# A mixture-of-experts block: the router tile by tile, scatters by pairs of experts, the last down product by column halves

## The edit

- Router: the transposes take the raw rows of `H`, the gain is multiplied into the router's weights once on GpSimd, and the row's 1/rms is multiplied into the logits. Transposes and logits of a tile lie between the output products of the next one.
- First gather: only its first half precedes the first expert's products; the second half lies after the first pair of slabs. A further small product collects each slot's affinity.
- Scatter: the affinity is applied when the down product is evicted, and the rows of two experts are scattered by one product of 128 rows instead of two of 64, during every second expert.
- Last expert: its down slabs hold 1024 rows of 512 columns each, in two transfers; each column half is multiplied, scattered, added, squared and multiplied by the final gain before the next. One root serves all four tiles, and ScalarE scales two of them.

```diff
...
+                if e == NE - 1:
+                    half, part = divmod(r - 8, 2)
+                    return (8, 512), [w[512 * b:512 * b + 512, 512 * half:512 * half + 512].rearrange("(p k) n -> p k n", p=P)
+                                      for b in (2 * part, 2 * part + 1)]
...
+                if n >= 12 * NE - 4:
+                    sp.dma_start(dst[:, 0:4, :], src[0]).then_inc(w_loaded[n % WRING], 16)
+                    sp.dma_start(dst[:, 4:8, :], src[1]).then_inc(last_loaded[n - 12 * NE + 4], 16)
...
+            pool.tensor_tensor(w_small, w_small, gain_u[3][:, :, None].broadcast_to([P, KT, NE]), ALU.mult).then_inc(router_scaled, 1)
...
+            pool.tensor_tensor(tile_rstd[:, 0:4], tile_mean[:, 0:4], minus_half.broadcast_to([P, 4]), ALU.pow).then_inc(last_root, 1)
...
+            def rows_turned(i):
+                pe.wait_ge(*drained(("out2", i, 1, 1)))
+                tile_transposes(("u", 3), i, H[:, i, :])
+
+            def router(i, ks):
+                if ks[0] == 0:
+                    tile_done(("u", 3), i)
...
+                bank = led.bank(("router", i))
+                for k in ks:
+                    mm = pe.matmul(bank[:, 0:NE], hnT[:, k, P * i:P * i + P], w_small[:, k, :], start=(k == 0), stop=(k == KT - 1))
+                if ks[-1] == KT - 1:
                     mm.then_inc(filled, 1)
@@ -1135,22 +1186,19 @@
...
             for i in range(1, TT):
-                for half in range(2):
-                    out_rows2(i, half)
-                if i >= 2:
-                    pre(3, i - 2, hn[:, i - 2, :])
-            pre(3, 2, hn[:, 2, :])
-            pre(3, 3, hn[:, 3, :])
-            for i in range(TT):
-                tile_done(("u", 3), i)
-            pe.wait_ge(router_loaded, 16)
-            pe.wait_ge(*led.freed(("router",)))
-            bank = led.bank(("router",))
-            for i in range(TT):
-                for k in range(KT):
-                    mm = pe.matmul(bank[:, NE * i:NE * i + NE], hnT[:, k, P * i:P * i + P], w_small[:, k, :],
-                                   start=(k == 0), stop=(k == KT - 1))
-            mm.then_inc(filled, 1)
+                out_rows2(i, 0)
+                rows_turned(i - 1)
+                if i < TT - 1:
+                    out_rows2(i, 1)
+                    router(i - 1, range(KT))
+                else:
+                    out_group2(i, 1, *out_groups[0])
+                    out_group2(i, 1, *out_groups[1])
+                    router(i - 1, range(0, 5))
+                    out_group2(i, 1, *out_groups[2])
+                    router(i - 1, range(5, KT))
+            rows_turned(TT - 1)
+            router(TT - 1, range(KT))
@@ -1176,33 +1224,52 @@
...
+            def gather_affinities(q):
+                bank = moe_bank(("affs", q))
+                for n in range(2):
+                    e = 2 * q + n
+                    for i in range(TT):
+                        for part in range(2):
+                            mm = pe.matmul(bank[64 * part:64 * part + 64, n:n + 1], ohp[:, i, CAP * n:CAP * n + CAP],
+                                           aff[:, NE * i + e:NE * i + e + 1], start=(i == 0), stop=(i == TT - 1))
+                mm.then_inc(moe_filled, 1)
...
+            def scatter(q, halves=(0, 1)):
+                pe.wait_ge(*moe.drained(("y", NE - 1, halves[0]) if q == PAIRS - 1 else ("y", 2 * q + 1)))
+                pe.wait_ge(*moe.drained(("where", q)))
                 for i in range(TT):
-                    for half in range(2):
-                        r = slice(64 * half, 64 * half + 64)
-                        bank = moe_bank(("add", e, i, half))
-                        pe.matmul(bank[:, :], ohT[r, P * i:P * i + P], yrow[r, :], start=True, stop=True
+                    for half in halves:
+                        bank = moe_bank(("add", q, i, half))
+                        pe.matmul(bank[:, :], ohT[:, P * i:P * i + P], yrow[:, 512 * half:512 * half + 512], start=True, stop=True
                                   ).then_inc(moe_filled, 1)
 
-            gather(0)
+            pe.wait_ge(picks_ready, 1)
+            gather_half(0, 0)
+            gather_affinities(0)
             for e in range(NE):
                 xe = xs[(e // 2) % 2]
                 if e % 2 == 0:
-                    pe.wait_ge(*moe.drained(("xs", e // 2, 1)))
+                    pe.wait_ge(*moe.drained(("xs", e // 2, 1 if e else 0)))
                 for kq in range(4):
+                    if e == 0 and kq == 1:
+                        gather_half(0, 1)
+                    if e == 0 and kq == 2:
+                        pe.wait_ge(*moe.drained(("xs", 0, 1)))
...
-                if e >= 1:
-                    scatter(e - 1)
-                bank = moe_bank(("where", e))
-                pe.matmul(bank[:, :], ident[0:NE, e:e + 1].broadcast_to([NE, P]), posT, start=True, stop=True
-                          ).then_inc(moe_filled, 1)
-                if e % 2 == 0 and e + 2 < NE:
-                    gather(e // 2 + 1)
+                if e % 2 == 0:
...
+                    if q + 1 < PAIRS:
+                        gather(q + 1)
...
+                if e == NE - 1:
+                    break
...
-            scatter(NE - 1)
+            for half in range(2):
+                bank = moe_bank(("y", NE - 1, half))
+                for b in range(4):
+                    part, late = divmod(b, 2)
+                    slab_ = 2 * half + part
+                    pe.wait_ge(*moe.drained(("hT", NE - 1, b)))
+                    if late:
+                        pe.wait_ge(last_loaded[slab_], 16)
+                    else:
+                        wd = expert_weights(12 * NE - 4 + slab_, 8, 512)
+                    for j in range(4):
+                        for c in range(2):
+                            mm = pe.matmul(bank[64 * c:64 * c + 64, 0:256], hT[:, 4 * b + j, :],
+                                           wd[:, 4 * late + j, 256 * c:256 * c + 256],
+                                           start=(b == 0 and j == 0), stop=(b == 3 and j == 3))
+                mm.then_inc(moe_filled, 1)
+                scatter(PAIRS - 1, (half,))
 
 
...
 
...
+                    act.wait_ge(moe_filled, moe.nth(("add", e // 2 - 1, TT - 1, 1)))
                 act.wait_ge(moe_filled, moe.nth(("y", e)))
-                act.activation(yrow, moe.bank(("y", e))[:, :], ACT.Identity).then_inc(moe_act, 1)
-            for i in range(TT):
-                h_squares(i, moe.drained(("add", NE - 1, i, 1)), rows_out[:, i, :])
+                act.wait_ge(*moe.drained(("affs", e // 2)))
+                slots = slice(64 * (e % 2), 64 * (e % 2) + 64)
+                for half in range(2):
+                    part = slice(64 * half, 64 * half + 64)
...
+                act.wait_ge(moe_filled, moe.nth(("y", NE - 1, half)))
+                for c in range(2):
+                    part, at = slice(64 * c, 64 * c + 64), 512 * half + 256 * c
+                    ins = act.activation(yrow[64:P, at:at + 256], moe.bank(("y", NE - 1, half))[part, 0:256], ACT.Identity,
+                                         scale=affs[(PAIRS - 1) % 2][part, 1:2])
...
+                for i in range(TT):
+                    act.wait_ge(*moe.drained(("add", PAIRS - 1, i, half)))
+                    if half or i:
+                        act.wait_ge(last_squared, TT * half + i)
+                    act.activation(last_junk, H[:, i, 512 * half:512 * half + 512], ACT.Square, scale=1.0 / 32.0,
+                                   accum_out=tile_ss[:, 2 * i + half:2 * i + half + 1]).then_inc(last_squared, 1)
...
+            for i in (2, 3):
+                act.wait_ge(rows_gained, TT + i + 1)
+                act.activation(rows_out[:, i, :], rows_out[:, i, :], ACT.Identity, scale=tile_rstd[:, i:i + 1]).then_inc(last_scaled, 1)
 
...
+            def raw_turned(i):
+                copy(hnT[:, 0:4, P * i:P * i + P], ("u", 3, i, 0), src=lambda b: b[:, :].rearrange("p (k t) -> p k t", k=4))
+
+            def logits(i):
+                dve.wait_ge(filled, nth(("router", i)))
+                dve.tensor_scalar(aff[:, NE * i:NE * i + NE], led.bank(("router", i))[:, 0:NE], tile_rstd[:, 4 + i:5 + i], None, ALU.mult
+                                  ).then_inc(by_dve, 1)
...
+            for i in range(1, TT):
+                out_rows(i, 0)
+                raw_turned(i - 1)
+                pre(3, i - 1, hn[:, i - 1, :])
+                out_rows(i, 1)
+                logits(i - 1)
+            raw_turned(TT - 1)
+            step(dve.memset(scratchT, 1.0))
+            pre(3, TT - 1, hn[:, TT - 1, :])
+            logits(TT - 1)
...
+            def slot_affinities(q):
+                if q >= 2:
+                    dve.wait_ge(*moe.drained(("y", 2 * q - 3)))
+                dve.wait_ge(moe_filled, moe.nth(("affs", q)))
+                dve.tensor_copy(affs[q % 2], moe.bank(("affs", q))[:, 0:2]).then_inc(moe_dve, 1)
...
```

(192 more changed lines are left out.)

63 lines of the change are left out of this document (28 added, 35 removed).

## What the kernel has to compute

```python
x = x + mixed @ w_out[i]
x = x + expert_choice_moe(rms_norm_2(x, norm2_g[i]), w_router[i], w_gate[i], w_up[i], w_down[i])
return rms_norm_2(x, final_g)

def expert_choice_moe(h, w_router, w_gate, w_up, w_down):
    aff = jax.nn.softmax(h @ w_router, axis=-1)
    gate, idx = lax.top_k(aff.transpose(0, 2, 1), cap)              # cap = 64 tokens for each expert
    xs = jax.vmap(lambda hb, ib: hb[ib])(h, idx)
    a = jnp.einsum('becd,edf->becf', xs, w_gate)
    b = jnp.einsum('becd,edf->becf', xs, w_up)
    y = jnp.einsum('becf,efd->becd', jax.nn.silu(a) * b, w_down)
    y = y * gate[..., None]
    return scatter_add(y, idx)                                      # to (L, D)
```

## Baseline

| | before |
|---|---|
| time, median of 3 (lowest to highest) | 2211.26 us (2210.86 to 2211.45) |
| the profiled execution's own time | 2213.1 us |
| its span in the profile | 2211.3 us |
| PE busy | 2083.3 us (94%) |
| DVE busy | 650.8 us (29%) |
| ACT busy | 403.3 us (18%) |
| HBM read over the span | 482.90 MB |

### Profiler output for the unedited kernel

The page is one execution under the profiler, slowest core; times in us unless marked ns, Lnnn a source line. Parts: engine busy times, 40 slices in busy tenths (PEclk is TensorE's granted clock), DMA queues, the critical chain, the costliest instruction groups (busy, mean ns, idle before and its releaser), DMA issues.

```text
span 2211.3 us, 19880 instructions
## 1 busy us (share of the span) xinstructions
PE 2083.3 (94%) x8032; PEld 986.4 (45%) x8032; DVE 650.8 (29%) x1386; ACT 403.3 (18%) x786; POOL 198.8 (9%) x262
## 2 busy tenths in 40 slices
PE   8999999999999999999998699999999999999996
PEld 3455454444666644544554443434343433434332
DVE  2233342212777622413534301212121211101113
ACT  1233331104455411110320000000000000000001
POOL 3000000002544400000210000000000000000000
PEclk9999999999999999999999699999999999999998
DMA  8211012202111142221142299999999999999993
GB/s 262 77 58 58 1 65 78 76 10 77 41 36 39 42 181 95 80 74 39 39 190 87 99 429 428 427 428 427 428 427 428 428 428 426 428 428 428 426 428 152
DMA packets 83994, 486.33 MB, mean 220 GB/s; under 512 B 5599, under 2 KB 37690, under 8 KB 59328
## 3 DMA queue, kind: packets, MB, share of 16 engines
q1 hardware_dynamic: 81248, 480.79, 53.3%
q0 software_dynamic: 2368, 4.16, 0.7%
q10 hardware_dynamic: 288, 0.11, 0.0%
HBM read 482.90 MB, written 2.34 MB: 219 GB/s over the span
## 4 chain that ended last, share of the span: by engine, by line
PE 77%; DMA 10%; DVE 9%; issue 2%; ACT 2%; POOL 0%; SPq 0%; DVEq 0%; POOLq 0%; ACTq 0%
PE bank L798 19%; PE bank L806 16%; PE bank L1214 12%; PE bank L1239 11%; DMA arena<-in_w_up 10%; DVE arena L2100 3%; PE bank L1186 3%; PE bank L1122 3%; PE bank L875 2%; DVE arena L2113 2%; PE bank L1007 1%; PE bank L955 1%; PE bank L1231 1%; PE bank L1076 1%; PE bank L788 1%
## 5 line engine op out<-in xcount | busy, mean ns | idle before, releaser
L1214 PE MATMUL bank<-arena 128*64 128x512 f32 x2048 | 452.3, 600 | 27.0 <-DMA arena<-in_w_up 26.2
L798 PE MATMUL bank<-arena 128*128 128x512 f32 x1024 | 455.0, 603 | 0.0
L806 PE MATMUL bank<-arena 128*128 128x512 f32 x832 | 362.7, 596 | 6.7 <-issue 4.2
L798 PEld LDWEIGHTS bank<-arena 128*128 128x128 f32 x1024 | 196.5, 194 | 243.3 <-issue 243.2
L2100 DVE SCALAR_TENSOR_TENSOR arena<-bank,small,arena 128x512 f32<-128x512 f32 x128 | 89.9, 746 | 720.7 <-PE bank L1197 719.2
L1214 PEld LDWEIGHTS bank<-arena 128*64 128x64 f32 x2048 | 153.7, 138 | 322.3 <-issue 321.3
L806 PEld LDWEIGHTS bank<-arena 128*128 128x128 f32 x832 | 157.9, 191 | 201.6 <-issue 198.7
L1239 PE MATMUL bank<-arena 128*64 128x512 f32 x1024 | 240.4, 630 | 0.0
L1278 ACT ACTIVATE arena<-bank 128x512 f32<-128x512 f32 (+3 forms) x136 | 74.2, 550 | 529.1 <-PE bank L806 205.0
L1239 PEld LDWEIGHTS bank<-arena 128*64 128x64 f32 x1024 | 75.5, 146 | 152.3 <-issue 150.8
L1494 ACT ACTIVATE arena<-bank 64x512 f32<-64x512 f32 x64 | 37.7, 589 | 548.5 <-PE bank L1214 458.7
(11 more groups left out here) (272 smaller groups left out, 1567.7 us busy)
## 6 DMA issues: line engine op xcount, KB each, us to landing
arena<-in_w_gate SPq DMA_DIRECT2D x64, 2048.0 KB, 22.2
arena<-in_w_up SPq DMA_DIRECT2D x64, 2048.0 KB, 24.0
arena<-in_w_down SPq DMA_DIRECT2D x64, 2048.0 KB, 23.0
arena<-in_att_w_in SPq DMA_DIRECT2D x12, 1024.0 KB, 11.3
arena<-in_rec_w_in SPq DMA_DIRECT2D x12, 1024.0 KB, 5.7
arena<-in_ple_w_gate SPq DMA_DIRECT2D x4, 2048.0 KB, 14.3
arena<-in_w_in SPq DMA_DIRECT2D x6, 1024.0 KB, 7.7
arena<-in_att_w_in SPq DMA_DIRECT2D x2, 2048.0 KB, 14.5
```

Of the source, the lines that this page charges most:

```text
L798: mm = pe.matmul(bank[:, :], w[:, k, c:c + P], xT[:, k, :], start=(k == 0), stop=(k == KT - 1))
L806: mm = pe.matmul(bank[:, 0:n], xT[:, k, P * i:P * i + P], w[:, k, c:c + n], start=(k == 0), stop=(k == kt - 1))
L1214: mm = pe.matmul(banks[f][64 * part:64 * part + 64, :], xe[:, k, CAP * (e % 2):CAP * (e % 2) + CAP], w[:, kk, 512 * f:512 * f + 512], star ...
```

## Expected

The prediction took weight transfer to bound the kernel from the first expert on; 2211.3 less 10 us at the stream's start and 10 us after it gave 2191 us, range 2183 to 2201.

## Measured

The kernel now needs 1.1% less time.

The changed kernel takes 2186.95 us (median of 4, 2185.63 to 2189.15) against 2211.06 us on the same chip: a ratio of 0.9893, 95% interval 0.9876 to 0.9910, or 24.1 us less. Its profiled execution took 2186.45 us, with a span of 2184.7 us.

A forecast was written before the change was run, and what follows sets the result against it.

The forecast's parts named there:

- The kernel is the start of a fixed stream, the stream, and what follows: Whole kernel: weight transfer binds from the first expert on, so time is stream start, fixed stream and what follows its end.
- The start: 12 us: Ahead of the weight stream: earlier logits, shorter picking and the split gather bring 12 us, 10 after 2 of bubble.
- the sum had about 9: Router: moving transposes and logits of three tiles ahead brings the logits about 8.5 to 9 us forward.
- an estimated 8.5 us of delay: Router: transposes and logits of three tiles, moved ahead of the output products' end, delay that end by 8.5 us.
- Behind the products: After the output products: one tile's transposes, copies and a quarter of the logits stay, about 6.5 us instead of 23.6.
- The half gather: Ahead of the first expert: half of the gather's 9.97 us leaves the front, less about 2.5 us of affinities.
- bubble in the ring: Weight slab ring: the half gather between its first two frees may cost the stream 2 us.
- What follows the stream: 10 us: From the last gate and up products to the end, 56 us before: a net 10 us less.
- The last expert free of the scatter and adds of the one before: Last expert: without the preceding expert's scatter and adds, its down products start about 8 us earlier.
- The column halves and the one root: Tail: hidden first-half adds and one root for four save about 5 us; second eviction and scatter cost about 5.
- Fewer scatter products in the middle buy nothing: Middle of the weight stream: the transfer is fixed, so a lighter scatter there saves no time.
- the strongest way to the other side: Seven expert pairs: heavier even experts empty the ring by 3.5 us each, last 2 KB-piece slabs arrive late; about 2216 us.

## Looking back

### Why the prediction was right, and which terms were mis-sized

The forecast was 2191 us (2183 to 2201), faster with a chance of 0.93; the kernel takes 2186.95 us instead of 2211.06. The main cause is that the stream of expert weights, which runs at 425 to 428 GB/s behind its first slice, starts about 16.6 us earlier in the profiled runs (most of it the router, 12.8 us), and that what follows it is 10.1 us shorter.

- *The kernel is the start of a fixed stream, the stream, and what follows.* Right. From the first free of the ring to the last gate and up products it took 897.2 us before and 899.1 after. With the old scatter by single experts put back into the middle (together with the old tail) it took 899.8 us.
- *The start: 12 us.* Too small; about 16.6 us were measured. With the router part and the split gather alone on the kernel before, the time was 2196.46 us, 15.8 us less than before on that chip. With the router part alone undone the kernel took 2200.55 us and its stream started 12.8 us later: the router is worth 12.8 us, where the sum had about 9. The term that was mis-sized most is the price of the transposes and logits that move between the output products: an estimated 8.5 us of delay to the end of those products, for three tiles and without a row for this work at the high clock. Between large products the granted clock is 1.00; a tile's transposes take 0.87 us there (1.98 for the last tile's, behind the products before the change) and its logits 1.69 (3.46 in the old group of 13.82 us for four tiles, at 0.50). The trace of before also shows one tile's transposes ahead of that end already, at 0.87 us; so two tiles' transposes and the logits of two tiles and 10 of 16 instructions of a third moved, 6.1 us by these rows. The measured delay was about 6.3 us: 4.6 between the two traces, and 1.7 by which the trace of the changed kernel was already ahead of the router. Behind the products 5.6 us stayed, where 6.5 was said, and from the logits to the first gather it took 0.9 us less, where 0.5 was said. The Trainium skill, in "TensorE: Matmul & The Clock Gate", section "What's actually happening", says that "the default state is throttled, and activity releases the throttle"; the trace agrees in so far as the same products cost 3.46 us a tile behind the gap at 0.50 and 1.69 us at 1.00. It differs in that the old group, busy for 5.00 of 5.00 us in a window by the profile, stayed at 0.50.
- *The half gather: 5 us less, 2.5 us of affinities (the small product that collects each slot's weight), 2 us of bubble in the ring.* The affinities took 1.03 us. With the whole gather ahead of the first expert again, the stream started 3.5 us later, 4.8 us once a head start of about 1.3 us in that trace is taken out, so the second half was priced rightly. The bubble was right too: in that run the middle fell from 899.1 to 897.4 us.
- *What follows the stream: 10 us.* Right in sum, 10.1 us, with the weight elsewhere. The last expert free of the scatter and adds of the one before is worth about 9 us (8 was said): 11.4 us to the first down product became 2.1. The column halves and the one root were to bring about 2 us net; with the old tail put back on the scatter by pairs the kernel took 2188.77 us and the stretch grew by 0.8 us. The one root was to save 5 us; from the last add to the end it was 14.5 us before (2196.85 to 2211.3) and 10.8 after (2173.92 to 2184.7), 3.7 us less. By difference the column halves cost about 3 us; no run shows the two apart.
- *Fewer scatter products in the middle buy nothing; the strongest way to the other side was a ring emptied by the even experts, with the last slabs late because of their 2 KB pieces.* The first half held. The second names a real mechanism that the change stays clear of: with every scatter product of the first seven pairs issued twice the kernel took 2208.50 us, 20 us more by the ratios to before, all of it in the middle. The queue's longest wait for a free slab was then 30.2 us; in the changed kernel it is 23.4 us and behind the first expert no slice of the plateau is below 425 GB/s. The first half is thus true only while that wait stays short, and the prediction put no number to it. The last slabs did move more slowly, 386 GB/s in this window of the changed kernel, but its chain has no wait for them:

```profile
2140.00:2145.00 5.00, 5.00 (x26) 1.95 (x24) 0.75 (x2) 1.18 (x2) 0.00 (x0) 1.00 1.05 386
```

Sum by the traces: 16.6 - 1.9 + 10.1 = 24.8 us; 24.1 us were measured.

### What to carry to other kernels

When a saturated stream fills most of a kernel, cut the span at the event that restarts it and at its last landing, and price only what lies outside; then check the reserve inside, by the longest wait of the issuing queue, since here a lighter middle gained nothing while a heavier one cost 20 of 24 us. Small products were cheaper between large ones (1.69 against 3.46 us a tile), and such a price is to be read from rows at the clock of that place. The end of the stream was shortened by moving the earlier experts' work out of the last one (about 9 us); the finer split of the last one, with its one root, brought 0.8 us.

### What the runs showed of the hardware that was not expected

- A TensorE that the profile counts as busy can lose the high clock: with the logits in one group the busy time was 4.50, 4.59 and 5.00 us of three windows of 5 us, and the granted clock 1.00, 1.00 and 0.59. The last is a mean of the two levels: 1.00 (2.4 GHz) until about 1211 us, 0.50 (1.2 GHz) from there. Before the change the group ran for 13.82 us at 0.50 without a rise. What the clock follows, if not this busy time, no run shows.
- One root for all tiles lets the four stores start together, and each is slower. The stores of the result, first of before, then of after:

```profile
DMA to landing us min/median/max: 2.6/2.6/2.6
```

```profile
DMA to landing us min/median/max: 2.7/3.7/4.3
```

  Issued within 2.2 us (2177.7 to 2179.9) they take up to 1.7 us longer to land than those issued 2.8 us apart, which gives back part of the 3.7 us above. The Trainium skill, in "DMA: Bandwidth & Descriptors", section "Issuing engines are not separate DMA queues", says that DMAs from the scalar, sync or gpsimd engine run on the same 16 DMA engines and interleave, whichever engine started them. All stores here come from one queue, so the trace shows only that they share the 16 engines: before, about one at a time, they moved 210 GB/s at a DMA share of 0.52 in a window of 5 us; after, four together moved 382 to 426 GB/s, in slices of 0.375 us. First a window of before, then the slices of after from 2170 us:

```profile
2200.00:2205.00 5.00, 0.00 (x0) 0.00 (x0) 3.23 (x9) 0.00 (x0) 1.08 (x2) 0.50 0.52 210
```

```profile
GB/s 0 0 0 0 0 0 0 0 22 0 0 0 0 0 0 0 0 0 0 0 0 0 120 393 426 382 404 393 404 393 415 415 404 404 415 382 240 0 0 0
```
